# Dummy TensorE products and a new order of work in a delta-rule recurrence on 8 cores

**Trace summary.** The page is one execution under the profiler, slowest core; times in us unless marked ns, Lnnn a source line. Parts: engine busy times, 40 slices in busy tenths (PEclk is TensorE's granted clock), DMA queues, the critical chain, the costliest instruction groups (busy, mean ns, idle before and its releaser), DMA issues. The chain is left out here.

```text
span 1833.8 us, 38770 instructions; the slowest of 8 cores (1801.9 to 1833.8 us)
## 1 busy us (share of the span) xinstructions
PE 1531.5 (84%) x16505; PEld 1403.9 (77%) x16505; DVE 864.2 (47%) x1888; ACT 607.1 (33%) x1099; POOL 375.4 (20%) x297
## 2 busy tenths in 40 slices
PE   6899999995588888878887878887778764889997
PEld 6899999994477777767777767776657643879997
DVE  5655556951543334343445443444353222766752
ACT  4211102231244434344434443343333101544441
POOL 2000001741212222222232321222213221010001
PEclk9999999997557767688878776677876555989998
DMA  5422112543000000000000000010100013735560
GB/s 174 149 78 78 63 44 70 182 149 110 20 20 20 5 17 20 21 20 2 21 20 20 21 21 1 20 30 2 30 3 1 24 29 125 244 115 182 186 208 33
DMA packets 87945, 118.19 MB, mean 64 GB/s; under 512 B 15392, under 2 KB 71328, under 8 KB 87648
## 3 DMA queue, kind: packets, MB, share of 16 engines
q1 hardware_dynamic: 87776, 115.71, 19.9%
HBM read 94.92 MB, written 20.77 MB: 63 GB/s over the span
## 5 line engine op out<-in xcount | busy, mean ns | idle before, releaser
L63 PE MATMUL a_pp<-a_xh,a_wh 128*128 128x384 f32 (+2 forms) x824 | 265.5, 322 | 14.2 <-DVE a_wl L182 12.1
L64 PE MATMUL a_pp<-a_xl,a_wh 128*128 128x384 f32 (+2 forms) x824 | 263.9, 320 | 0.0
L65 PE MATMUL a_pp<-a_xh,a_wl 128*128 128x384 f32 (+2 forms) x824 | 263.9, 320 | 0.0
L865 ACT ACTIVATE b_inv<-b_pC 128x512 f16<-128x512 f32 (+1 forms) x195 | 115.5, 592 | 292.3 <-PE b_pC L1381 291.7
L63 PEld LDWEIGHTS a_pp<-a_xh,a_wh 128*128 128x128 f32 x824 | 160.8, 195 | 15.0 <-issue 12.0
L64 PEld LDWEIGHTS a_pp<-a_xl,a_wh 128*128 128x128 f32 x824 | 160.6, 195 | 0.0
L65 PEld LDWEIGHTS a_pp<-a_xh,a_wl 128*128 128x128 f32 x824 | 160.5, 195 | 0.0
L1052 DVE TENSOR_TENSOR b_x<-b_pB,b_lvl 128x256 f16<-128x256 f32 (+1 forms) x246 | 98.3, 414 | 106.4 <-PE b_pB L1368 105.4
L1380 PE MATMUL b_pC<-b_x,b_inv 64*64 64x64 f16 (+1 forms) x1944 | 113.1, 211 | 37.1 <-DVE b_x L1052 37.1
L1380 PEld LDWEIGHTS b_pC<-b_x,b_inv 64*64 64x64 f16 (+1 forms) x1944 | 88.0, 122 | 68.8 <-DVE b_x L1052 40.3
L1368 PE MATMUL b_pB<-b_inv,b_ph 64*64 64x64 f16 (+1 forms) x1944 | 81.5, 211 | 60.7 <-DVE b_x L1052 37.2
(11 more groups left out here) (255 smaller groups left out, 3782.7 us busy)
## 6 DMA issues: line engine op xcount, KB each, us to landing
c_wraw<-in_w_ffn_in SPq DMA_DIRECT2D x44, 512.0 KB, 4.3
a_wraw<-in_w_in SPq DMA_DIRECT2D x38, 512.0 KB, 4.5
b_fm<-s_fm SPq DMA_DIRECT2D x14, 832.0 KB, 5.5
c_wraw<-in_w_ffn_out SPq DMA_DIRECT2D x16, 704.0 KB, 4.4
s_fm<-a_out SPq DMA_DIRECT2D x52, 192.0 KB, 1.9
a_xraw<-in_xT SPq DMA_DIRECT2D x16, 384.0 KB, 6.0
s_fm<-a_out SPq DMA_DIRECT2D x33, 128.0 KB, 1.7
c_wraw<-in_w_branch SPq DMA_DIRECT2D x8, 512.0 KB, 10.0
```

What stands on the lines that cost most here:

```text
L63: pe.matmul(out, lhs[0], rhs[0], start=first, stop=False)
L64: pe.matmul(out, lhs[0], rhs[1], start=False, stop=False)
L65: return pe.matmul(out, lhs[1], rhs[0], start=False, stop=last)
L865: act.activation(inv64[0:n, g, :, :, 0:min(n, HB)], second64(l, g)[0:n, :, :, 0:min(n, HB)], ACT.Copy).then_inc(S["tc"], 1)
```

**Starting point.**

| | us |
|---|---|
| median of 3 runs (1833.24, 1846.94, 1882.40) | 1846.94 |
| profiled execution | 1835.69 |
| span of its slowest core (core 2) | 1833.8 |
| spans of all cores | 1801.9 to 1833.8 |
| mean granted clock of PE, by core | 0.800 to 0.818 |

**Computes.**

```python
def step(s, inp):
    r_t, w_t, k_t, v_t, kk_t, a_t = inp
    sa = jnp.einsum('bhvk,bhk->bhv', s, -kk_t)
    s = (s * w_t[:, :, None, :]
         + sa[..., None] * (kk_t * a_t)[:, :, None, :]
         + v_t[..., None] * k_t[:, :, None, :])
    return s, jnp.einsum('bhvk,bhk->bhv', s, r_t)
```

**Change tried.** A tile `zeros` of 128x512 in f16 is set to 0. `keep_clock(n)` issues n products of the identity with `zeros` into pA, which nothing reads; it is called in `key_sums`, `rates`, `decays` and `spread_norms` for t > 0, twice around the last `first_inverse` in `between`, and at slot (4, 1). The waits there change their order so that a dummy product never overwrites what is still to be read. In every level, groups 0 and 2 also get one product with `zeros` into the bank of pC that `second_products` then writes. In the branch without outputs, `states`, `values` and all of `inner` move to earlier slots, with `take_state` and `scale_state` on DVE; ACT's copy of the values moves too. The products of `solve` write 128 columns instead of 64 (the upper half is overwritten by the next head). The diff:

```diff
--- before.py
+++ after.py
@@ -455,6 +455,7 @@
         pmap, pscale = m.sb("pmap", [P, 2, P]), m.sb("pscale", [P, 2])
         cnt0, cnt1 = m.sb("cnt0", [P, 2, P]), m.sb("cnt1", [P, 2, P])
         pace = m.sb("pace", [P, H])
+        zeros = m.sb("zeros", [P, 512], F16)
         mhalf, gneps = m.sb("mhalf", [P, H]), m.sb("gneps", [P, H])
 
         fm = m.sb("fm", [P, NSH, P])
@@ -891,7 +892,7 @@
                         decays(t + 1, ep, 1.0, "ep")
                     if (l, g) == (3, 0):
                         decays(t + 1, em, -1.0, "em")
-                    if (l, g) == (4, 0):
+                    if (l, g) == ((4, 2) if outputs else (3, 1)):
                         values(t + 1)
                 if q >= 0 and (l, g) == (1, 1):
                     take(q, 1, "u", "us")
@@ -1144,13 +1145,13 @@
                         rated(t + 1)
                     if (l, g) == (4, 2):
                         decayed(t + 1)
-                if q >= 0 and not outputs and (l, g) == (3, 0):
+                if q >= 0 and not outputs and (l, g) == (2, 2):
                     take_state(q)
                 if outputs and (l, g) == (3, 1):
                     norm_mean(q)
                 if outputs and (l, g) == (4, 1):
                     take_state(q)
-                if t <= NT and (l, g) == ((4, 2) if outputs else (4, 1)):
+                if t <= NT and (l, g) == ((4, 2) if outputs else (3, 1)):
                     scale_state(t)
                 if outputs and (l, g) == (4, 2):
                     norm_var(q)
@@ -1196,6 +1197,7 @@
             dve.memset(tw[64:P], 0.0).then_inc(S["zeroed"], 1)
             dve.wait_ge(S["zeroed"], done(3))
             dve.memset(tw[64:65], 1.0).then_inc(S["zeroed"], 1)
+            dve.memset(zeros[:], 0.0).then_inc(S["zeroed"], 1)
             dve.wait_ge(S["hb"], done(3))
             sums(0)
             log_decay(0)
@@ -1234,11 +1236,17 @@
                     ins = pe.transpose(dst_of(b), src_of(b), ident[:] if tok_out else ident[0:n, 0:n])
                 ins.then_inc(S[sem], 1)
 
+            def keep_clock(n):
+
+                for _ in range(n):
+                    pe.matmul(pA[:, 1], ident16[:], zeros[:], start=True, stop=True)
+
             def key_sums(t):
 
                 n = size(t)
+                pe.wait_ge(S["am"], done(step0(t) - 1))
+                keep_clock(2 if t else 0)
                 pe.wait_ge(S["sq"], done(t))
-                pe.wait_ge(S["am"], done(step0(t) - 1))
                 for b in range(RB):
                     mm = pe.matmul(pA[0:n, 0, 384 + 2 * b:386 + 2 * b], sq[:, b, 0:n], hsel[:], start=True, stop=True)
                 mm.then_inc(S["ss"], 1)
@@ -1254,6 +1262,7 @@
             def rates(t):
                 n = size(t)
                 pe.wait_ge(S["tz"], done(t))
+                keep_clock(1 if t else 0)
                 for b in range(RB):
                     mm = pe.matmul(blk(pA, b, n), wiclr[64:P, b * P:b * P + P], fm[64:P, 18, 0:n], start=True, stop=True)
                 mm.then_inc(S["a"], 1)
@@ -1271,8 +1281,9 @@
             def spread_norms(t):
 
                 n = size(t)
+                pe.wait_ge(S["em"], done(t))
+                keep_clock(2 if t else 0)
                 pe.wait_ge(S["rb"], done(t))
-                pe.wait_ge(S["em"], done(t))
                 turn6(lambda b: blk(pA, b, n), lambda b: be[:].rearrange("p b t -> p (b t)")[0:n, b * P:b * P + P], n, "rt", False)
 
             def values(t):
@@ -1374,6 +1385,8 @@
                 pe.wait_ge(S["xm"], done(lix(t, l, g)))
                 if 3 * l + g >= 2:
                     pe.wait_ge(S["tc"], done(lix(t, l, g) - 2))
+                if g != 1:
+                    pe.matmul(pC[:, (3 * l + g) % 2], ident16[:], zeros[:], start=True, stop=True)
                 o, w = second64(l, g), min(n, HB)
                 for h in range(4):
                     for r in blocks(n):
@@ -1459,7 +1472,8 @@
                     pe.wait_ge(S["bonc"], done(fx(q + 1)))
                 pe.wait_ge(S["ttf"], done(3 * q + 2))
                 for k in hs:
-                    mm = pe.matmul(pdh(pD, k, n), tt[0:n, k, 0:n], xu[0:n, 0, hc(k)], start=True, stop=True)
+                    w, c = HD if k == H - 1 else 2 * HD, (k % 6) * HD
+                    mm = pe.matmul(pD[0:n, k // 6, c:c + w], tt[0:n, k, 0:n], xu[0:n, 0, k * HD:k * HD + w], start=True, stop=True)
                     if k == H - 1:
                         mm.then_inc(S["u"], 1)
 
@@ -1537,15 +1551,22 @@
                     if (l, g) == (4, 2):
                         gate(q)
                 else:
+                    if q >= 0 and (l, g) == (1, 2):
+                        states(q, range(0, 3))
                     if q >= 0 and (l, g) == (2, 0):
-                        states(q, range(0, 3))
-                    if q >= 0 and (l, g) == (2, 2):
                         states(q, range(3, RB))
-                    if (l, g) == (3, 2):
+                    if (l, g) == (3, 0):
                         values(t + 1)
+                    if (l, g) == (4, 0):
+                        inner_waits(t)
+                        inner(t, range(0, 4))
+                    if (l, g) == (4, 1):
+                        inner(t, range(4, 8))
+                        if ahead:
+                            pe.wait_ge(S["kn"], done(t + 1))
+                            keep_clock(2)
                     if (l, g) == (4, 2):
-                        inner_waits(t)
-                        inner(t, range(0, 6))
+                        inner(t, range(8, H))
 
             def between(t):
 
@@ -1559,8 +1580,6 @@
                 if joins(t):
                     join(t, 1)
                     join(t, 2)
-                if not outputs and t <= NT:
-                    inner(t, range(6, H))
                 if t <= NT:
                     residual(t, 0)
                     residual(t, 1)
@@ -1584,10 +1603,13 @@
                     kept_keys(t + 1)
                     first_inverse(t + 1, 1)
                     kept_rates(t + 1)
+                    pe.wait_ge(S["am"], done(step0(t + 1) + steps(t + 1) - 1))
+                    keep_clock(2)
                     first_inverse(t + 1, 2)
+                    keep_clock(2)
 
             pe.wait_ge(first_in, landed(NFIRST - 1))
-            pe.wait_ge(S["zeroed"], done(4))
+            pe.wait_ge(S["zeroed"], done(5))
             pe.wait_ge(S["hb"], done(3))
             key_sums(0)
             decay_in(0)
```

**Outcome.** Faster: a run takes 5.5% less time than it did.

| | before | after |
|---|---|---|
| median of the runs, us | 1846.71 (4 runs) | 1758.99 (4 runs) |
| lowest, highest, us | 1833.24, 1882.4 | 1734.84, 1820.51 |
| ratio | | **0.9451**, 95% interval 0.9277 to 0.9624 |
| profiled execution, its span | 1835.69, 1833.8 | 1734.84, 1732.9 |

The kernel is faster by 5.5%. The medians also hold executions in which one die ran longer; the ratio and all that follows leave those out.

What follows compares the result with a forecast made beforehand. It took PE's chain, often at the low clock in the state tiles, as the bound: 103 + 19 + 4 - 1 = 125 us off 1835.69 gives 1711, plus a third of 11 us: 1714 us, range 1665 to 1775.

Steps and rivals of the forecast that it cites:

- What bounds the kernel: State tiles: PE's chain, much of it at the low clock; 57.25 us a tile, 46.0 us at full clock.
- What the dummies buy: State tiles: clock stays up but for one short fall in every second tile, about 0.7 us a tile.
- the sum of a state tile: One state tile: 46.0 + 4.8 + 0.1 - 2.6 - 0.4 - 0.6 + 1.3 + 0.7 = 49.3 us, from 57.25.
- The price of a dummy: State tile: 0.22 us each, 0.43 at the low clock; 22 of them 4.8 us, 9.5 at most.
- The moves: `inner` into level 4 fills 2.6 us of waits, first half of `states` fills 0.6; `scale_state` goes to level 3.
- Zeros don't count: Rival, all dummies: clock ignores zeros and stays about 0.74; about 1924 us, slower; 0.06 shared with another rival.
- Busy share decides: Rival, PE: only idle gaps matter, so dummies where PE is busy buy nothing; 1892 to 1903 us; 0.06 shared.
- Only part stays warm: Rival, state tiles: 13.4 us stay at the low clock, 76 us more, 1790 us; partly warm had chance 0.14.
- The new order gives more: Rival, state tiles: `inner` and `states` cover the waits, about 46 us a tile, 1664 us; no separate chance given.
- The next two tiles: The two tiles after the 13 state tiles: 9 + 10 = 19 us less.
- the end of the recurrence: Last part of the recurrence, 159.00 us, full doubling levels only in its first third: 4 us less.

Runs made afterwards that it cites:

- e1: The changed kernel without any of its 22 dummy products, new order and wide solve kept: ratio 0.916, state tile 45.7 us on the mean of cores.
- e2: The changed kernel without the ten dummies of the doubling levels, the other twelve kept: ratio 0.922, state tile 46.4 us on the mean.
- e5: e1 with only `inner` back in its old place: ratio 0.973, state tile 53.2 us on the mean.
- e9: e5 with twelve dummies in level 4, where the new order has `inner`: ratio 0.936 (lowest over lowest), state tile 48.6 us.
- e3: The changed kernel with the old order back, 22 dummies and wide solve kept: ratio 1.012, state tile 57.5 us on the mean.
- e8: e3 with 0.7 in place of zeros in the dummies: ratio 1.012, state tile 57.3 us on the mean.
- e7: e1 with five dummies in PE's longest wait (1.7 us, before a first product): ratio 0.909, state tile 44.9 us on the mean.
- e12: e9 with its dummies on a quarter of the array (64 rows and 64 columns): ratio 0.939, state tile 48.8 us on the mean.
- e4: The changed kernel with every dummy on a quarter of the array (64 rows and 64 columns): ratio 0.954, state tile 50.2 us.

**Why the number held and the reason didn't.**

*The number.* 1714 us was forecast, 1758.99 measured, inside 1665 to 1775; of the profiled execution 125 us less were forecast and 101 came.

*What bounds the kernel: right.* It is PE at the low clock in the state tiles. A microsecond there costs 10.6 / (30.0 - 4.7) = 0.42 us from core 2 of before to core 0 of e1, as the earlier trace rows gave (0.35 to 0.43).

*What the dummies buy: wrong.* This is the step that failed. It credited them with the way from 57.25 to 46.0 us. Its terms give the new order -2.3 us a tile and the dummies -5.75 (-11.25 for the clock, +4.8 for their time, +0.7 for what still falls). Measured on the mean of the cores are -11.0 for the new order with no dummy in the kernel, and then +4.6 for the dummies. That the total still fell into the range is luck: two large errors of opposite sign. Set right for core 0 of after, the sum of a state tile is: full clock and new order 42.7 us (e1's 44.7 less 4.7 x 0.42), dummies 4.7, what stays at the low clock 7 x 0.42 = 3.0, together 50.4. The forecast had 43.8, 4.8 and 0.7, so its end values were near, and its reason for 43.8 was not. The long fall is gone, but 7 us at the low clock stay in each tile, where one short fall in two tiles was forecast.

*The price of a dummy: nearly right.* 10 x 0.32 + 12 x 0.22 = 5.8 us, less 1.1 us of PE's waits (9.4 to 7.4 us a tile from before to e1, 6.3 in after). The ten of the levels were mis-sized, 0.32 for 0.22. Taking them away saved 3.9 us, more than 3.2. Waits don't explain that, as PE waits 6.8 us a tile without them (e2, core 0) and 6.3 with them; the low clock does in part: 4.2 us a tile stand at it in e2, 6.8 in after (means of the cores), which at 0.42 is 1.1 us. Why the clock is lower with them is open.

*The moves: right in place, wrong in worth.* Waits in level 4 fell from 1.5 and 1.1 to 0.8 us, and without dummies the waits of a tile by 2.0 where fills less new waits gave 2.3. The move of `inner`, costed at the waits that it fills, was the edit that mattered most for the clock.

*Where the reading went wrong.* The earlier trace rows show 28% busy at 1.00, then 13.7 us fully busy at 0.50. The prediction took this as evidence against the idle gaps. It fits them as well: in this kernel the clock falls behind the gap, not in it, and the busy stretch pays. The prediction noted that what went before counts, and named the 64x64 products and the key sums beside the waits, but sized nothing for filling the waits. e5 and e9 settle it for level 4: the same narrow products, with the waits filled but for 1.0 us, don't bring the long fall. The Trainium skill (page "TensorE: Matmul & The Clock Gate", "A second HAM failure mode: psum-queue depth-cycling") tells of a kernel in which short idle spells between groups of products are frequent enough to make the clock swing between its two levels. By that, waits of 1.0 us and less can do it where they come close together, and this case agrees: a tile of 53.2 us with them (e5), 48.6 us with all but 1.0 us of them filled (e9).

*The rivals.* Zeros don't count: fell (the clock rose from 0.74 to 0.84 in e3, and 0.7 did no better in e8). Busy share decides: it got little weight and a time (1892 to 1903) that left out what the order does for the clock by filling waits; with the new order the dummies do lose time, as it said. Only part stays warm: true in kind, 7 us a tile stay low. The new order gives more, 1664 us: true of the order, as e1 has 1683 and e7 1666, and hidden in after by its dummies. That the number could come out while the order does the work was not among the rivals, and none of the signs that the prediction named could have told the two apart; only taking the dummies away did. *The rest.* The next two tiles gained 13 us for 19 forecast, the end of the recurrence nothing for 4, the last stage ran 3 us longer.

**What to carry to other kernels.**

When the clock falls while an engine is fully busy, look at the waits just ahead of the fall; first move real work into them, which both fills the wait and holds the clock, and use dummy products only for what is left, sized to end before the wait does. A dummy among work that the chain waits for costs its full time and more (0.39 us each for the ten of the levels, where 0.22 us was forecast). Where a change does two things that should each raise the clock, measure each alone, since a total that comes out as forecast doesn't say which one did it.

**What was unexpected of the hardware.**

Moving one block of 36 passes by a few microseconds put 13.6 us of work, its own and other, from the low clock to the full one (e5 against e1). The operands didn't matter (zeros or 0.7: 1.012 both), and a quarter of the array held the clock nearly as well as all of it in the waits of level 4 (e12 against e9), but less well spread over the tile (27 us at the low clock in some tiles of e4, in none of after). Cores of one execution can settle in different patterns with the same program: in e1 five stood at 0.95 and three at 0.85 to 0.87, 3 us a tile apart.
